# Fetching the experts of 128 of the 512 tokens by indirect DMA, and a dense product for the other 384

## What was changed

The first 128 tokens leave the dense products. For them GpSimd fetches, by indirect DMA, one row of the first table per token and expert (128 DMAs of 128 rows of 4 KB), DVE forms each dot product with the token's own row, and 128 more indirect DMAs fetch rows of the second table, which TensorE adds up with 128 x 32 diagonal weights into 32 PSUM partitions at a time. The dense products serve the other 384 tokens. The gate table is built for 384 tokens, in one native fp32 matmul of 128 columns per token in place of one fp32r matmul of 256. The output is token-major, with 18 matmuls of 512 columns per chunk, and so are the residual, the last norm and the store.

```diff
+GT = P
+NT = S - GT
...
+    ("expert_u_rows", (NK, P, D)), ("norm_final_rows", (P, D)),
...
-OUTPUTS = [("out_t", (P, KD, S))]
+OUTPUTS = [("out_t", (P, QT, D))]
...
+        OCT = 8
+        NG = NT // TG
+
+        g_dram = nc.dram_tensor("g_scratch", (NG, NK // OCT, P + 8, OCT, TG), F32).ap()
+        h_dram = nc.dram_tensor("h_scratch", (NK, P, NT), F32).ap()
...
+        rows_b = [at(f"rows_b{i}", [P, BT, NK], scr(4 * i)) for i in range(2)]
+        rows_a = [at(f"rows_a{i}", [P, BT, NK], scr(8 + 4 * i)) for i in range(2)]
...
+        x_tok, y_acc = bank_pair[2], att_bank[0:2]
...
+        UG = 5
+        ug = [at(f"ug{i}", [P, D], o) for i, o in enumerate((XH + 12 * KB, XL + 12 * KB, scr(20), scr(24), scr(28)))]
+        VQ = 4
+        vg = [at(f"vg{i}", [P, D], o) for i, o in enumerate(
+            (XH, XH + 4 * KB, XH + 8 * KB, scr(12), XL, XL + 4 * KB, XL + 8 * KB, scr(16)))]
 
...
+        w_diag = at("w_diag", [P, NK // VQ * VQ * 32], RAW)
...
+        acc = [bank_pair[0], bank_pair[1], bank_pair[3]]
...
+        PRE = 40
+        EXP_AT = 14
+        TURN_AT = (28, 32, 36, 37)
+        RES_AT = (3, 4, 5, 6)
+        MID_STEP, MID_BATCHES = 18, 12
+        MID = NBATCH // MID_BATCHES * MID_STEP
         POST = NK - PRE - MID
...
+        def gathers_by(c):
+
+            return 0 if c < 26 else 1 if c < 27 else 2 if c < 38 else min(P, 2 + 3 * (c - 37) // 2)
+
+        def block_of(n):
+            return PRE + n * MID_STEP // MID_BATCHES
+
+        def dots_by(c):
+            return max(2, gathers_by(c) - 1) if c < NK - 1 else P
...
+        def load_g(sp, o):
+
+            if o == 1:
+                sp.wait_ge(sem("dot_done"), P)
+            if o >= 2:
+                sp.wait_ge(sem("h_f"), 4 + OCT * (o - 1))
+            sp.dma_start(g_in[o % 2][:, :, :, :], g_dram[:, o, 0:P].rearrange("g p c t -> p g c t"))\
+              .then_inc(sem(f"g_loaded{o % 2}"), 16)
...
+        def gather_u(pool, j):
+
+            if j == 0:
+                pool.wait_ge(sem("pk_keys"), 1)
+            if j == 1:
+                pool.wait_ge(sem("x_turned"), 1)
+            if j == 2:
+                pool.wait_ge(sem("pk_keys"), QT)
+            if j >= UG:
+                pool.wait_ge(sem("dot_done"), j - UG + 1)
+            pool.indirect_dma_start(ug[j % UG][:, :], None, u_rows, bass.IndirectOffsetOnAxis(idx_u[:, j:j + 1], 0))\
+                .then_inc(sem(f"ug_loaded{j % UG}"), 16)
+
+        def gather_v(pool, i):
+
+            if i == 0:
+                pool.wait_ge(sem("u_used"), 2 + NK)
+                pool.wait_ge(sem("pk_idx"), 1 + QT)
+            if i >= 2:
+                pool.wait_ge(sem("vg_used"), i - 1)
+            for q in range(VQ):
+                b, t = i % 2 * VQ + q, i + 32 * q
+                pool.indirect_dma_start(vg[b][:, :], None, v_rows, bass.IndirectOffsetOnAxis(idx_v[:, t:t + 1], 0))\
+                    .then_inc(sem(f"vg_loaded{i % 2}"), 16)
+
...
+            for c in range(NK):
+                split_u_lo(pool, c)
+                for j in range(gathers_by(c - 1), gathers_by(c)):
+                    gather_u(pool, j)
+            for k in range(QUADS):
                 for n in range(4):
-                    split_v_lo(pool, i, n)
+                    split_v_lo(pool, 4 * k + n)
+                for i in {0: (0, 1), 1: (), 2: (2, 3)}.get(k, (k + 1,)):
+                    if i < QUADS:
...
-                pairs = [(u_hi[s][:, k, :], u_lo[s][:, k, :], xh[:, k, :], xl[:, k, :]) for k in range(KD)]
-                products(pe, u_bank[s][:, :], pairs).then_inc(sem("u_used"), 1)
+                pairs = [(u_hi[s][:, k, :], u_lo[s][:, k, :], uh[:, k, :], ul[:, k, :]) for k in range(KD)]
+                products(pe, u_bank[s][:, 0:NT], pairs).then_inc(sem("u_used"), 1)
...
+            def turn_x():
+
+                pe.wait_ge(sem("u_nrm"), KD + 1)
+                for k in range(KD):
+                    last = pe.transpose(x_tok[:, k * P:(k + 1) * P], x0[:, k, :], ident[:, :])
+                last.then_inc(sem("x_turned"), 1)
+
...
+            def table(i, n, half):
+
+                if half == 0:
+                    pe.wait_ge(sem("a_rows"), i * MID_BATCHES + (n + 1))
+                    pe.wait_ge(sem("b_rows"), i * MID_BATCHES + (n + 1))
+                pe.wait_ge(sem("g_free"), i * (2 * MID_BATCHES) + (2 * n + half + 1))
+                for t in range(HALF):
+                    a, b = rows_a[n % 2][:, half * HALF + t, :], rows_b[n % 2][:, half * HALF + t, :]
+                    done = pe.matmul(gate_bank[half][:, t * NK:(t + 1) * NK], a, b, start=True, stop=True)
+                done.then_inc(sem("g_done"), 1)
...
+            def outputs(tt, c, start, stop):
+                s = c % 4
+                tokens = slice(tt * P, (tt + 1) * P)
+                for n, (h, v) in enumerate(((h_hi, v_lo), (h_lo, v_hi), (h_hi, v_hi))):
+                    for half in range(2):
+                        cols = slice(half * S, (half + 1) * S)
+                        last = pe.matmul(acc[tt][:, cols], h[s][:, tokens], v[s][:, cols], start=start and n == 0,
+                                         stop=stop and n == 2)
+                return last
...
-            def outputs(m, s, start, stop):
-                cols = slice(m * P, (m + 1) * P)
-                pe.matmul(psum[m][:, :], v_lo[s][:, cols], h_hi[s][:, :], start=start, stop=False)
-                pe.matmul(psum[m][:, :], v_hi[s][:, cols], h_lo[s][:, :], start=False, stop=False)
-                return pe.matmul(psum[m][:, :], v_hi[s][:, cols], h_hi[s][:, :], start=False, stop=stop)
...
+            def gathered(i):
+
+                pe.wait_ge(sem("w_step"), 3)
+                pe.wait_ge(sem(f"vg_loaded{i % 2}"), 16 * VQ * (i // 2 + 1))
+                for half in range(2):
+                    for q in range(VQ):
+                        w = w_diag[:, (i * VQ + q) * 32:(i * VQ + q + 1) * 32]
+                        last = pe.matmul(y_acc[half][32 * q:32 * q + 32, :], w, vg[i % 2 * VQ + q][:, half * S:(half + 1) * S],
+                                         start=(i == 0), stop=(i == NK // VQ - 1))
+                last.then_inc(sem("vg_used"), 1)
+
...
+                if q == 1:
+                    gathered(0)
+                if q >= 1:
+                    gathered(q)
...
+            def dot(j):
+
+                if j == 0:
+                    dve.wait_ge(sem("x_turned"), 1)
+                rows = ug[j % UG]
+                dve.wait_ge(sem(f"ug_loaded{j % UG}"), 16 * (j // UG + 1))
+                dve.tensor_tensor_reduce(out=rows[:, :], in0=x_tok[:, :], in1=rows[:, :], scale=1.0, scalar=0.0, op0=ALU.mult,
+                                         op1=ALU.add, accum_out=dots[:, j:j + 1]).then_inc(sem("dot_done"), 1)
...
+                for j in range(done, dots_by(block_of(n))):
+                    dot(j)
+                done = dots_by(block_of(n))
...
+                if c == 3:
+                    dve.wait_ge(sem("u_lo"), 4 + NK)
+                    link(dve.memset(w_diag[:, :], 0.0))
+                if c == 5:
+                    dve.wait_ge(sem("dot_done"), P + 1)
+                    dve.tensor_tensor(w_tok[:, :], dots[:, :], g_tok[:, :], ALU.mult).then_inc(sem("w_step"), 1)
+                if c == 8:
+                    dve.wait_ge(sem("w_step"), 2)
+                    for q in range(VQ):
+                        ins = dve.tensor_copy(w_diag[:, q * 32:q * 32 + 31 * (VQ * 32 + 1) + 1:VQ * 32 + 1],
+                                              y_acc[0][:, q * 32:(q + 1) * 32])
+                    ins.then_inc(sem("w_step"), 1)
...
+            def residual(tt):
+
+                wait(dve, ("vg_used", NK // VQ) if tt == 0 else ("out_done", NK + tt))
+                bank = bank_pair[2] if tt == 0 else acc[tt - 1]
+                dve.tensor_tensor(out_sb[:, tt, :].rearrange("p (k t) -> p k t", t=P), bank[:, :].rearrange("p (k t) -> p k t", t=P),
+                                  resid[:, :, tt * P:(tt + 1) * P], ALU.add).then_inc(sem("n6_res"), 1)
+
+            def final(tt):
+
+                dve.wait_ge(sem("n6_std"), 2 * tt + 2)
+                link(dve.reciprocal(out_stat[:, 2, tt:tt + 1], out_stat[:, 1, tt:tt + 1]))
+                dve.scalar_tensor_tensor(out=out_sb[:, tt, :], in0=out_sb[:, tt, :], scalar=out_stat[:, 2, tt:tt + 1],
+                                         in1=gain_row[:, :], op0=ALU.mult, op1=ALU.mult).then_inc(sem("n6_out"), 1)
...
```

More of the change, by code:

```diff
@@ new lines, in build_program @@
+        h_lo = [at(f"h_lo{i}", [P, NT], scr(6 + 1.5 * i), F32R) for i in range(4)]
+        w_diag = at("w_diag", [P, NK // VQ * VQ * 32], RAW)
+        gain_row = at("gain_row", [P, D], WH)
+        out_sq = at("out_sq", [P, D], WH + 4 * KB)
+        out_stat = at("out_stat", [P, 3, QT], WH + 14 * KB)
+        out_sb = at("out_sb", [P, QT, D], WL)
+        acc = [bank_pair[0], bank_pair[1], bank_pair[3]]
+        NBATCH = NT // BT
+        GB = TG // BT
+        LOWEST = -3.0e38
```

(201 more changed lines are left out.)

310 lines of the change are left out of this document (135 added, 175 removed).

## The program it belongs to

```python
def peer_ffn(u, w_q, sub_keys, u_tab, v_tab):      # u: (1, 512, 1024), tables: (16384, 1024)
    ...
    top_s, top_i = lax.top_k(s, K)                  # K = 16, of 128 keys, twice for each of 8 heads
    ...
    best_s, best_j = lax.top_k(cand, K)
    expert = jnp.take_along_axis(cand_i, best_j, axis=-1)     # 8 x 16 = 128 experts per token
    g = jax.nn.softmax(best_s, axis=-1).astype(u.dtype)
    def chunk(args):
        xc, ec, gc = args
        act = jax.nn.gelu(jnp.einsum('cd,chkd->chk', xc, u_tab[ec]), approximate=False)
        return jnp.einsum('chk,chkd->cd', gc * act, v_tab[ec])
...
    h = h + peer_ffn(rms_norm_2(h, norm_ffn[l]), ...)
    return rms_norm_2(h, norm_final)
```

## Baseline

| | before |
|---|---|
| median of 3 runs | 2914.97 us |
| profiled execution, its span | 2912.42 us, 2910.7 us |
| TensorE matmul, weight load busy | 2778.1 us (95%), 2260.4 us (78%) |
| DVE, ScalarE, GpSimd busy | 1597.3, 1162.4, 1205.9 us |
| DMA | 375.96 MB, mean 129 GB/s |
| chain that ended last | TensorE 88%, DVE 6%, ScalarE 3% |

### Its profile

One profiled execution on the slowest core, in us unless ns is written; L12 is line 12 of the kernel. 1 busy time (PEld: TensorE's weight loads), 2 busy tenths in 40 slices (PEclk: granted clock), 3 DMA queues, 4 the chain that ended last, 5 costly groups with the idle time before them and its releaser, 6 DMA issues.

```text
span 2910.7 us, 35502 instructions
## 1 busy us (share of the span) xinstructions
PE 2778.1 (95%) x13098; PEld 2260.4 (78%) x13098; DVE 1597.3 (55%) x2730; ACT 1162.4 (40%) x2158; POOL 1205.9 (41%) x481
## 2 busy tenths in 40 slices
PE   7978999999998889989999999999999999999997
PEld 5844788887885578878887888888888888888885
DVE  3367652342227633649995777774005555555554
ACT  2256322223125632445333777775233223222232
POOL 4692354454420024334355333333444444444441
PEclk9978999999998899999999999999999999999999
DMA  3200222324220012322244556657456655566561
GB/s 132 73 0 29 73 89 91 110 79 154 101 69 5 1 57 88 116 92 82 91 142 142 165 189 210 212 187 232 145 187 214 197 192 192 193 194 192 190 197 63
DMA packets 222327, 375.96 MB, mean 129 GB/s; under 512 B 11152, under 2 KB 142608, under 8 KB 211216
## 3 DMA queue, kind: packets, MB, share of 16 engines
q1 hardware_dynamic: 222224, 374.68, 39.3%
HBM read 305.43 MB, written 69.21 MB: 129 GB/s over the span
## 4 chain that ended last, share of the span: by engine, by line
PE 88%; DVE 6%; ACT 3%; POOL 1%; issue 1%; DMA 1%; DVEq 0%; SPq 0%; ACTq 0%; POOLq 0%
PE bank L258 18%; PE bank L259 18%; PE bank L260 18%; PE bank L1961 8%; PE bank L1962 8%; PE bank L1963 8%; PE bank L1944 2%; DVE cacc L454 2%; POOL w_lo L250 1%; PE bank L1206 1%; DVE att_e L1420 1%; PE bank L1215 1%; PE bank L1241 1%; PE bank L659 1%; ACT w_hi L245 1%
## 5 line engine op out<-in xcount | busy, mean ns | idle before, releaser
L250 POOL TENSOR_TENSOR w_lo<-w_raw,w_hi 128x2048 fp32r<-128x2048 f32 (+2 forms) x96 | 422.5, 4402 | 666.1 <-ACT w_hi L245 665.9
L1723 POOL TENSOR_TENSOR u_lo<-u_raw,u_hi 128x1024 fp32r<-128x1024 f32 x128 | 321.4, 2511 | 461.2 <-ACT u_hi L1717 461.2
L2154 DVE TENSOR_TENSOR h_lo<-h_raw,h_hi 128x512 fp32r<-128x512 f32 x128 | 308.8, 2412 | 352.6 <-ACT h_hi L1745 352.6
L1740 POOL TENSOR_TENSOR v_lo<-v_raw,v_hi 128x1024 fp32r<-128x1024 f32 x128 | 307.5, 2403 | 377.8 <-ACT v_hi L1736 377.8
L1961 PE MATMUL bank<-h_hi,v_lo 128*128 128x512 f32 x1024 | 399.2, 390 | 4.2 <-DVE h_lo L2154 4.2
L258 PE MATMUL bank<-xh,u_lo 128*128 128x512 f32 x1024 | 400.5, 391 | 1.3 <-POOL u_lo L1723 1.1
L259 PE MATMUL bank<-xl,u_hi 128*128 128x512 f32 x1024 | 399.5, 390 | 0.0
L1962 PE MATMUL bank<-h_lo,v_hi 128*128 128x512 f32 x1024 | 399.0, 390 | 0.0
L1963 PE MATMUL bank<-h_hi,v_hi 128*128 128x512 f32 x1024 | 398.9, 390 | 0.0
L260 PE MATMUL bank<-xh,u_hi 128*128 128x512 f32 x1024 | 398.7, 389 | 0.0
L258 PE MATMUL bank<-xh,w_lo 128*128 128x512 f32 x768 | 306.2, 399 | 28.4 <-POOL w_lo L250 14.8
(11 more groups left out here) (379 smaller groups left out, 4851.7 us busy)
## 6 DMA issues: line engine op xcount, KB each, us to landing
w_raw<-w_small SPq DMA_DIRECT2D x80, 1024.0 KB, 4.9
u_raw<-expert_u SPq DMA_DIRECT2D x128, 512.0 KB, 3.7
v_raw<-expert_v SPq DMA_DIRECT2D x128, 512.0 KB, 5.1
h_scratch<-h_act SPq DMA_DIRECT2D x128, 256.0 KB, 2.2
g_scratch<-stage SPq DMA_DIRECT2D x8, 4096.0 KB, 16.5
h_raw<-h_scratch SPq DMA_DIRECT2D x128, 256.0 KB, 2.7
g_in<-g_scratch SPq DMA_DIRECT2D x64, 512.0 KB, 4.1
w_raw<-w_small SPq DMA_DIRECT2D x8, 768.0 KB, 4.3
```

The lines of the kernel that those rows point to most:

```text
L250: pool.tensor_tensor(wl[g % 2][:, :n], raw[g % 2][:, :n], wh[g % 2][:, :n].bitcast(F32), ALU.subtract).then_inc(sem("lo_done"), 1)
L1723: pool.tensor_tensor(u_lo[c % 2][:, :, :], u_raw[c % 4][:, :, :], u_hi[c % 2][:, :, :].bitcast(F32), ALU.subtract)\
L1740: pool.tensor_tensor(v_lo[c % 4][:, :], v_raw[c % 4][:, :], v_hi[c % 4][:, :].bitcast(F32), ALU.subtract)\
L2154: dve.tensor_tensor(h_lo[c % 4][:, :], h_raw[c % 4][:, :], h_hi[c % 4][:, :].bitcast(F32), ALU.subtract)\
```

## Timing with the edit

New time over old: 0.9419, so faster.

The changed kernel takes 2746.51 us (median of 4 runs, 2744.39 to 2751.03) for 2915.62 us before; the ratio is 0.9419, with a 95% interval of 0.9405 to 0.9434. It is 169 us faster, within the range that was given and 33 us under its point.

The account below looks back on a forecast made before the run. TensorE was taken to bound the last two stages: -292 us, then +57 to +228 us for gathered matmuls, gave 2680 to 2851 us. With some 30 us of starving on the cheaper branch it predicted 2780 us, 8 in 10 within 2680 to 2900.

Parts of the forecast that it names:

- Fewer columns, fewer matmuls: Both expert stages on TensorE: 384-column matmuls at about 0.17 us, 18 for 24 per output chunk; -170 and -174 us.
- the first stage's products: First expert stage, 128 chunks: each goes from 24 x 0.226 to 24 x 0.17 us on TensorE, -170 us.
- The gathered sums: Output stage: 256 gathered fp32 matmuls on TensorE add about 57 us side by side or 228 us one after another.
- the cheaper branch: Output stage: four 32-column tiles run side by side, so the 256 gathered matmuls cost about 57 us; total 2680 us before starving.
- starving: TensorE waiting as DMA nears its limit of some 310 to 320 GB/s: some 30 us added on the cheaper branch.
- The table in fp32: Gate table in first stage: 384 native fp32 matmuls at some 0.28 us, 108 us for the 61 us replaced, +47 us.
- The new transposes: Transposes added to TensorE's work: +15 us.
- the dear one: Output stage: the 256 gathered matmuls run one after another at 0.89 us, 228 us; total 2851 us.
- The strongest way to slower: GpSimd in both expert stages: an indirect DMA holds it 3.5 us, kernel some 3015 us; chance of slower 0.12.
- The end: Kernel's ending: it loses about 10 us of its waits.

## Afterwards

### Why the prediction was right, and where it was off

**Main cause.** The kernel is faster because TensorE's time set both expert stages (the first with the first expert table, the output stage with the second) and the dense products shrank from 512 to 384 tokens. With the fetches taken out of the changed kernel it takes 2628.94 us: the dense part and the shorter ending alone save 287 us of the 2915.62. The fetched path for the other 128 tokens gives 118 us of that back, 62 us in the output stage and 55 us in the first. What remains is the measured 169 us.

**Fewer columns, fewer matmuls.** The prediction took a matmul of 384 columns at 0.17 us, from 0.226 us for 512 and about 0.12 us for 256, and 18 matmuls in place of 24 for an output chunk. From these it had 170 us saved in the first stage and 174 us in the output stage. The trace shows 0.173 us, by which the first stage's products save some 162 us. Without the fetches the output stage is 172 us shorter than before (701.7 to 529.9 us). This step held.

**The gathered sums.** The prediction left open whether 256 fp32 matmuls with 32 columns of weights cost 228 us one after another or 57 us if four run side by side, each in a tile of 32 columns with 32 PSUM partitions of its own. They run side by side. Sixteen of them take 3.57 us, and with all four sums sent to the same 32 partitions 13.85 us; the kernel then takes 2910.35 us. With the fetches out, the output stage is 61.8 us shorter, close to the 57 us. The Trainium skill, TensorEngine Tiling (Array Packing), section Theoretical Speedup, gives up to 4 times for a dimension of 32 or less; by that the cheaper branch was the one to expect, and the trace agrees with 3.88 times. The predicted 2780 us lay between the branches, above the 2710 us that the cheaper one came to with its allowance for starving. That is one reason why it was high against 2746.51 us.

**The table in fp32.** The prediction priced a token's fp32 matmul of 128 columns at 0.28 us, 108 us in all. It measured 0.214 us, 82 us in all, so this term was 26 us too high. The row that it started from, 891 ns for 512 columns, gives 0.22 us for a quarter of them. The new transposes, put at 15 us, are 40, and eight of them took 0.79 us: some 4 us.

**Starving, the term that was mis-sized.** The prediction saw that DMA would come close to its limit, which it put at 310 to 320 GB/s (one window of 100 us moved 340), and added 30 us. The first stage became 48 us shorter where the terms had promised 108 (170 less 47 less 15), and at the measured prices they come to 137 (162 less 21 less 4). So starving was some 90 us in this stage. TensorE's waits for GpSimd's split (the low part of a chunk) grew from 1.1 to 66.7 us. In the longer of them TensorE's granted clock fell to 0.50, 1.2 of the 2.4 GHz, and TensorE then worked 33 us of the stage at this level, which cost 17 us in place of 1.7 before. Some 9 us stand in neither list. Of the 90 us the fetches made 55, as the stage takes 665.9 us without them and 720.6 with them. Two limits made these 55 us, one behind the other, in the stretch in which the gate table is built (the table stretch) and just behind it:

- The first is an order on in-order queues. A fetch on GpSimd waits for a dot that frees its buffer; the dot stands on DVE behind a table copy; the copy waits for TensorE; and the next chunk's split stands behind the fetch. With the dots moved ahead of the copies, the fetches' waits fell from 127.0 to 13.1 us, yet the kernel gained only 7 us (2739.90).
- The second is the bytes. DMA stood at a share of 0.90 and 321 GB/s. Once the order let go, chunks arrived late: ScalarE's waits for them rose from 55.6 to 74.9 us. TensorE's own waits became fewer and longer, up to 12.7 us, and the half clock cost 26 us in place of 17. With fetches of 512 bytes in place of 4 KB, and the old order, the kernel gained 10 us (2736.44) and the table stretch not one percent.
- With both taken away the kernel took 2695.16 us, and the first stage 668.3 us against 665.9 us with no fetches at all.

The other part, some 35 us, is there without any fetch, and the prediction did not name it. 12 us of waits for the split lie beside the routing, since a split of 2.4 us there took 4.4 to 6.6 us and a chunk now lasts only 24 x 0.173 = 4.2 us in place of 5.4. Another 9 us lie behind the table stretch, where two chunks arrived late even so. The half clock cost 15 us without the fetches, for 1.7 us before the change. That the routing on DVE is what stretches the split, and what the clock costs, was read from the traces alone; no experiment took either away by itself.

**How close the number came.** That 2780 us missed by only 33 us is in part luck. On the branch that came true the prediction's terms sum to 2680 us. In that sum the table and the transposes were some 37 us too dear and the first stage's products were given 8 us too much, and starving, 30 us beside it, was 60 us too small. The point lay halfway between the branches, and the weight on the dear one covered the starving.

**The strongest way to slower.** It had an indirect DMA hold GpSimd for 3.5 us. It holds it for 0.95 us, and 128 fetches with their dots cost the first stage some 2 us (668.3 against 665.9) once neither order nor bytes stood in the way.

**The end.** The last matmuls to the end took 19.9 us and now take 8.7; the prediction's 10 us less was right.

### What to carry to other kernels

When one engine's work is cut by a quarter, ask of each engine that feeds it whether its own time, and its place in an in-order queue, still fits the shorter step: an instruction that waits for a buffer also holds up everything behind it. An experiment that frees one limit and gains nothing doesn't acquit that limit. Two limits in series show when both are taken away, so the last run should combine the two. And look at the granted clock behind the waits: here 67 us of waits went with another 17 us lost at half clock.

### What was not expected of the hardware

- DVE's subtraction for the low part of an activation takes 0.544 us or 2.4 us for the same 128 x 384 elements (min, median, max ns):

```profile
L2278 DVE TENSOR_TENSOR h_lo<-h_raw,h_hi x128: 544/2446/7170, 2139.5 to 2722.7; 128x384 fp32r<-128x384 f32 x128
```

  The long ones run beside GpSimd's split of 2.4 us and end 0.4 us behind it; the short ones run beside none. The Trainium skill, SBUF — State Buffer, section SBUF: two separate sides, has DVE and GpSimd take one pair of ports in turn, for a whole instruction each. The trace agrees, also on the other side: while DVE marks the routing's one-hot lists, GpSimd's split of the same size grows from 2.4 to as much as 6.6 us.
- A quarter of the columns less cost almost nothing in weight loads: a load of 128 x 128 shows 0.193 us, and yet a matmul starts every 0.173 us, close to three quarters of the 0.226 us for 512 columns.
- The 1420 us before the expert layer, whose work the change leaves alone, took 8.1 us more in the profiled execution after. Some 6.5 us of that lie in the attention between 870 and 1027 us, where the granted clock was 0.74 in a window that had 0.80 before; in the kernels of the experiments the same stretch before the first stage took from 1422.2 to 1426.3 us.
